# A decoder trunk step on one core: four layer-0 rankings begin twelve beats later in the woven schedule

### What is the reference?

```python
s1 = jnp.einsum('nhd,hkd->nhk', q[..., :half], sub_keys[:, 0])
s2 = jnp.einsum('nhd,hkd->nhk', q[..., half:], sub_keys[:, 1])
v1, i1 = lax.top_k(s1, 16)
v2, i2 = lax.top_k(s2, 16)
cand = (v1[..., :, None] + v2[..., None, :]).reshape(blk, 8, 256)
vals, ci = lax.top_k(cand, 16)
expert = take(i1, ci // 16) * 128 + take(i2, ci % 16)
gate = jax.nn.softmax(vals, axis=-1)
act = gelu(einsum('nd,nhkd->nhk', x, u_tab[expert]))
out = einsum('nhk,nhkd->nd', gate * act, v_tab[expert])
```

### Which lines change?

Each ranking r = 1 to 4 starts at beat 13 + 39(r - 1) where it started at 1 + 39(r - 1); the steps of ScalarE for them (spreading the indices, the exponential) move with it. The step of `SHARES` from one fold in four to two folds in four moves from beat 160 to beat 172, which takes one fold, in the group that starts at slot 64, from VectorE to TensorE.

```diff
     def beat(self, r):
-        return 1 + 39 * (r - 1)
+        return 13 + 39 * (r - 1)

-SHARES = ((0, (3,)), (160, (1, 3)), (300, (3,)), (393, (1, 3)), (483, ()), (577, (1, 3)), (772, ()), (836, (3,)),
+SHARES = ((0, (3,)), (172, (1, 3)), (300, (3,)), (393, (1, 3)), (483, ()), (577, (1, 3)), (772, ()), (836, (3,)),
           (950, (1, 2, 3)), (1154, ()), (1238, (1, 3)))
```

### What does the profiler show before the change?

One profiled execution on the slowest core, in us unless ns is written; L12 is line 12 of the kernel. 1 busy time (PEld: TensorE's weight loads), 2 busy tenths in 40 slices (PEclk: granted clock), 3 DMA queues, 4 the chain that ended last, 5 costly groups with the idle time before them and its releaser, 6 DMA issues. The chain is left out here.

```text
span 2478.3 us, 22621 instructions
## 1 busy us (share of the span) xinstructions
PE 1947.5 (79%) x6982; PEld 965.8 (39%) x6982; DVE 1454.4 (59%) x3329; ACT 735.0 (30%) x1752; POOL 1445.7 (58%) x1285
## 2 busy tenths in 40 slices
PE   5999798599878676887878768976878777759766
PEld 4435467344434232554522244553223333313311
DVE  1024357678565653487676366849447777764753
ACT  1111112488656311241112124412123333302211
POOL 2021006667877776578577576754557666457674
PEclk9985699799989798799899878987888999969889
DMA  6232507999999999989999999998889999889897
GB/s 202 102 118 97 187 21 269 377 354 363 360 411 412 401 402 392 344 298 403 355 407 407 387 399 333 333 402 311 302 320 403 364 365 385 345 321 402 301 372 277
DMA packets 253936, 805.63 MB, mean 325 GB/s; under 512 B 41780, under 2 KB 46392, under 8 KB 244344
## 3 DMA queue, kind: packets, MB, share of 16 engines
q0 software_dynamic: 176496, 673.82, 71.3%
q1 hardware_dynamic: 77176, 130.37, 14.7%
q10 hardware_dynamic: 144, 0.00, 0.0%
HBM read 798.37 MB, written 14.04 MB: 328 GB/s over the span
## 5 line engine op out<-in xcount | busy, mean ns | idle before, releaser
L3235 PE MATMUL g_acc<-g_vrow,g_diag 128*128 128x512 f32 (+1 forms) x1524 | 817.0, 673 | 221.6 <-DMA g_vrow<-in_peer_v_dram,f_idx 131.0
L3089 POOL DMA_INDIRECT f_u<-in_peer_u_dram,f_idx x576 | 652.0, 1132 | 455.5 <-DVE g_dot L3176 159.9
L3105 POOL DMA_INDIRECT g_vrow<-in_peer_v_dram,f_idx x576 | 680.6, 1182 | 343.8 <-issue 146.6
L3176 DVE CUSTOM_DVE_ANT_0 f_u<-f_u,f_h 128x1024 f32<-128x1024 f32 x576 | 692.6, 1220 | 216.7 <-DMA f_u<-in_peer_u_dram,f_idx 169.4
L3235 PEld LDWEIGHTS g_acc<-g_vrow,g_diag 128*128 128x128 f32 (+1 forms) x1524 | 279.7, 198 | 673.6 <-issue 520.5
L3149 DVE SCALAR_TENSOR_TENSOR x<-g_vrow,g_w,x 128x1024 f32<-128x1024 f32 x195 | 249.8, 1281 | 90.8 <-DMA g_vrow<-in_peer_v_dram,f_idx 82.6
L3201 ACT ACTIVATE g_diag<-const,g_w 128x128 f32<-128x128 f32 (+1 forms) x381 | 132.1, 379 | 177.3 <-DVE g_w L3132 171.6
L1241 PE MATMUL g_side<-g_slab 128*128 128x512 f32 (+3 forms) x288 | 124.1, 570 | 47.9 <-DMA g_slab<-in_nsa_w_in_dram 47.3
L1101 PE MATMUL g_side<-g_slab 128*128 128x512 f32 x256 | 136.4, 616 | 4.8 <-ACT g_cmp_v L1156 2.8
L2246 PE MATMUL g_side<-g_cmp_kT,g_q_blk 128*32 128x512 f32 x160 | 87.7, 632 | 42.9 <-DVE g_cmp_kT L2377 28.9
L1139 ACT ACTIVATE g_slab<-g_more 64x256 f32<-64x256 f32 x256 | 96.7, 378 | 63.1 <-PE g_more L1090 60.1
(11 more groups left out here) (409 smaller groups left out, 2384.5 us busy)
## 6 DMA issues: line engine op xcount, KB each, us to landing
g_slab<-in_nsa_w_in_dram SPq DMA_DIRECT2D x15, 2048.0 KB, 30.3
g_slab<-in_peer_w_q_dram SPq DMA_DIRECT2D x14, 2048.0 KB, 22.8
mp_w<-in_mlstm_w_in_dram SPq DMA_DIRECT2D x6, 2048.0 KB, 9.9
g_slab<-in_nsa_w_out_dram SPq DMA_DIRECT2D x6, 2048.0 KB, 33.1
f_u<-in_peer_u_dram,f_idx POOLq DMA_INDIRECT x576, 8.5
g_vrow<-in_peer_v_dram,f_idx POOLq DMA_INDIRECT x576, 8.2
g_slab<-in_state_win_kv_dram SPq DMA_DIRECT2D x8, 1024.0 KB, 8.7
out_win_s_dram<-in_state_win_kv_dram SPq DMA_DIRECT2D x1, 8128.0 KB
```

Source lines behind the costliest of these rows:

```text
L3089: pool.indirect_dma_start(u[:, i % RU, :], None, u_table, bass.IndirectOffsetOnAxis(ap=idx[:, col:col + 1], axis=0), element_offset=layer ...
L3105: pool.indirect_dma_start(vrow[:, i % RV, :], None, v_table, bass.IndirectOffsetOnAxis(ap=idx[:, col:col + 1], axis=0), element_offset=lay ...
L3176: dve.tensor_tensor_reduce(row, row, h[:, t, :], 1.0, 0.0, ALU.mult, ALU.add, dot[:, g % 2, k:k + 1]).then_inc(dotted, 1)
L3235: mm = pe.matmul(acc[0:n, a, :], diag[:, q % (2 * GRP), 0:n], vrow[:, i % RV, a * 512:a * 512 + 512], start=first and on_pe[i] == on_pe[GR ...
```

### How long did it take before?

| what | value |
|---|---|
| median of 3 runs | 2486.61 us |
| lowest, highest run | 2482.68, 2490.33 us |
| the profiled execution's span | 2478.3 us |
| TensorE busy | 1947.5 us (79%) |
| VectorE busy | 1454.4 us (59%) |
| ScalarE busy | 735.0 us (30%) |
| GpSimd busy | 1445.7 us (58%) |
| HBM traffic over the span | 328 GB/s |

### What happened to the run time?

The edit saved 0.63% of the run time.

The changed kernel takes 2471.64 us (median of 20 runs, 2463.08 to 2484.30) against 2487.32 us for the kernel before in the same sessions (20 runs, 2475.53 to 2499.58). The ratio is 0.9937 with a 95% interval of 0.9923 to 0.9951: 0.63%, or 15.7 us, faster.

The account below looks back on a forecast made before the run. The prediction took transfers to bound the stretch from the cached rows until the compression weights land and TensorE starts. Its terms, -6 + 2.5 = -3.5 us, gave 2483 us, range 2473 to 2493.

Parts of the forecast that it names:

- the largest term: At TensorE's start on the compression, 465.07 us before: 4 to 7 us sooner, entered as -6 us in the sum.
- VectorE does slots 1 to 6 inside its wait for scores: Before the first ranking: slots 1 to 6, about 1.2 us each, fill VectorE's 17.11 us wait; gathers leave from about 379 us.
- At slot 12 at most 3.5 us of that lead remains: TensorE's projections limit the lead to 3.5 us at slot 12 and 6.2 us at GpSimd's cached rows.
- the step that failed: From the cached rows to the compression: transfers bound; about 6 us of gathers gone earlier starts TensorE 4 to 7 us sooner.
- The rankings' twelve beats: Behind TensorE's compression start: 12 x 0.49 = 6 us of VectorE ranking no longer hidden, charged at 2 to 3 us.
- The fold that goes to TensorE: One fold moved to TensorE takes 1.3 us off VectorE and counts nothing in the sum.
- The other side: At the compression start: weights land no sooner, 6 us of ranking paid in full, 2493 us; slower by over 0.3% given 0.16.

### Why was the prediction wrong?

The prediction was 2483 us, 3.5 us faster, with a range of 2473 to 2493 us; measured were 2471.64 us and 15.7 us. The direction and the place were right, the largest term was not. Where two traces are compared below, "on a common clock" takes out that the first slot's dot product begins a few microseconds apart in them, 2.3 us later in the changed kernel; a slot is one column of gathered `u` and `v` rows.

- **VectorE does slots 1 to 6 inside its wait for scores, and the gathers leave from about 379 instead of 390.64 us.** Right in kind: the wait fell from 17.11 to 7.35 us, and the gather that had left at 390.64 us left at 383.42, or 381.1 us on a common clock.
- **At slot 12 at most 3.5 us of that lead remains, at GpSimd's gathers of the cached rows at most 6.2 us, since TensorE's projections do not move.** Right: 3.5 us at slot 12; the cached rows left at 417.72 us instead of 421.52 us, which is 6.1 us sooner on a common clock.
- **From there the transfers bound the stretch until the weights for compressing the cached blocks have landed; with 6 us of gathers gone earlier TensorE starts 4 to 7 us sooner.** This is the step that failed. TensorE started 14.2 us sooner on a common clock. The step counted the bytes that had gone ahead and took the weights' loads as one more share of them. What decided was the state of the queues at the moment of their issue. SyncE issues them one by one, and the issues last longer beside the gathers: 33.7 us from the first to the last before, 19.4 us after, 6.7 us where the gathers were held back first, 4.2 us where the loads went ahead of all gathers. The lead made GpSimd stand 8.97 us for the eighth projection, the DMA share from 416 to 418 us was 0.00 where it had been 0.91, and the loads went into that gap. That wait of GpSimd could have been worked out ahead: if the gathers leave 11.6 us sooner (379 for 390.64 us) and at the cached rows only 6.2 us of it can be kept, the other 5.4 us are a pause of GpSimd, just before the weights' loads are issued.
- **The rankings' twelve beats cost 2 to 3 us behind the start.** The term is too small to be seen. With rankings 2 to 4 moved and ranking 1 left in place, which brings the same twelve beats behind the start, the kernel took 1.0008 of the time before, with an interval of 0.9985 to 1.0030, so -4 to +7 us. In the changed kernel the dot product of slot 44 begins 21.3 us sooner, further ahead than the 14.2 us of the start.
- **The fold that goes to TensorE adds nothing.** No run took it apart; the kernel with rankings 2 to 4 moved has it too, so both together are within the same -4 to +7 us.
- **The other side, that the weights land no sooner and the ranking is paid in full.** It named the right transfer, but the weights landed 14.2 us sooner on a common clock: their loads were issued at the same time, and the issuing took 14.3 us less.

So the main cause of the 15.7 us is that TensorE begins the compression of the cached blocks 14.2 us sooner, because the weights for it land sooner. In both kernels TensorE had finished its work on the gathered `v` rows and stood for the weights, 17.20 us before and 10.37 us after, so it is the landing of the weights, and not that of the `v` rows, that set the start in both. With the weights' loads issued early in the kernel before, and nothing else changed, the ratio is 0.9928 (0.9902 to 0.9954), as much as the whole change by the ratio and two thirds of it by the medians. With the gathers held back until the eighth projection, so that the same loads meet drained queues, it is 0.9962 (0.9937 to 0.9987), although the gathers then leave 9.8 us later on a common clock. With the weights out of the way the `v` rows set the start, and there the lead of the gathers is worth less than half of the 14.2 us: with both the change and early weights TensorE starts 6.6 us sooner than with early weights alone. How much of the 14.3 us that the issuing gained comes from the pause in the gathers, and how much from fewer bytes being left to move, is argued and not shown: a kernel that had the lead and busy queues at the weights' issue was not tried. How a lead at the start turns into time at the end is open as well. In the traces the changed kernel is 19.7 us ahead at slot 570, near the end, the kernel with early weights 5.5 us and the one with held gathers 1.8 us, while the timed runs of the latter two are faster by 10.4 and 7.9 us in their medians.

The start's 14.2 us grew to 21.3 us at slot 44 while the second batch was compressed. The rows of VectorE's sum of the two halves, for the first and the second batch, are the stretch's own clock; kernel before, kernel after, and the kernel with rankings 2 to 4 alone moved:

```profile
501.44 0.68 DVE L1184 TENSOR_TENSOR g_slab<-g_side,g_slab 64x508 f32<-64x508 f32 x1 [8.51 <-ACT g_slab L1146]
...
546.46 0.68 DVE L1184 TENSOR_TENSOR g_slab<-g_side,g_slab 64x508 f32<-64x508 f32 x1 [7.56 <-ACT g_slab L1146]
```

```profile
489.19 0.68 DVE L1184 TENSOR_TENSOR g_slab<-g_side,g_slab 64x508 f32<-64x508 f32 x1 [2.42 <-ACT g_slab L1146]
...
529.64 0.68 DVE L1184 TENSOR_TENSOR g_slab<-g_side,g_slab 64x508 f32<-64x508 f32 x1 [2.15 <-ACT g_slab L1146]
```

```profile
497.50 0.68 DVE L1184 TENSOR_TENSOR g_slab<-g_side,g_slab 64x508 f32<-64x508 f32 x1 [10.60 <-ACT g_slab L1146]
...
537.91 0.68 DVE L1184 TENSOR_TENSOR g_slab<-g_side,g_slab 64x508 f32<-64x508 f32 x1 [2.32 <-ACT g_slab L1146]
```

The second batch takes 45.0 us before and 40.4 us in all three kernels in which rankings 2 to 4 begin later; in the two in which only the start is sooner it takes 43.7 and 43.9 us. So part of the further lead belongs to the later rankings. With those rankings alone moved it is given back by slot 128, which stands 1.1 us ahead; in the changed kernel, too, 21.3 us at slot 44 are 18.1 us at slot 80.

Two things of the Trainium skill bear on the failed step. The profile's row of a load on SyncE ends with its issue: here the biases' row is 0.64 us long and the transfer lands 16.0 us after its start. The Trainium skill, Perfetto Trace Analysis, "DMA Instruction — HWDGE (DVE, Sync)", says that this window lasts until all descriptors have been generated and the sequencer is free again, with the movement of the data outside it, and that the DMA engines begin early when there are more descriptors than their buffer holds. The trace agrees with the data being outside the window. That a long row means a full buffer is our reading; it fits that one and the same load of 16 KB has a row of 15.66 us beside the gathers and of 0.79 us without them, but no row tells which part of the window grew. The weights' loads and the gathers share the DMA engines here, with shares of 1.03 to 1.06 from 420 to 460 us in the kernel before. The Trainium skill, DMA: Bandwidth & Descriptors, "Queues, rings and completion order", says that each DMA engine takes turns between the queues for which it has work, a packet at a time; no run here shows the turns themselves.

### What carries over to other kernels?

When a transfer that gates an engine is issued beside a stream of gathers, look at how full the queues are at that moment, not at the bytes alone: the rows of the issuing queue tell it, since here the same load of 16 KB is issued in under 1 us or in over 15 us. Such loads belong ahead of the stream, as soon as their space is free; here that edit alone gave a ratio of 0.9928 to the kernel before, and the schedule change 0.9937. And follow a lead to the first event that doesn't move: what the lead exceeds the slack there becomes a pause of the engine, that pause is a gap in what the engine was feeding, and here the loads that held TensorE got through in it.

### What did the runs show of the hardware that had not been expected?

- One load of 16 KB, the last before the biases, has an issue row of 15.66 us beside the gathers, 3.20 us after a pause in the gathers, and 0.79 us with no gathers under way, and SyncE issues nothing else meanwhile. The first two loads of 256 KB are issued in 0.99 us in all four cases looked at (before, after, held gathers, early weights).
- A load of 0.5 KB lands 16.0 us after its issue beside the gathers (16.2 us after the change, 14.8 us after a pause) and 3.9 us with no gathers under way.
- The weights' loads by themselves, issued early, hold the DMA share at 1.06 from 355 to 360 us while only 206 GB/s are moved; the gathers move 388 GB/s at a share of 1.05 (450 to 460 us, kernel before).
- TensorE, idle from 448 to 465 us in the kernel before, came back at a granted clock of 0.50, the 1.2 GHz level, in which its first eight transposes took 1.94 us. They took the same 1.94 us in the changed kernel, after 10.37 us of idling, again at 0.50. Where it started right behind its `v` matmuls, with the weights loaded early, they took 1.04 us at a granted clock of 1.00.
